# Value products of sparse attention in column tiles, two heads at a time, with the result turned back

### What does this kernel compute?

```python
def dsa_attend(q, qi, wi, qpos, k, v, ki, kpos, topk):
    logits = jax.nn.relu(jnp.einsum('bqhd,bld->bqhl', qi, ki))
    index = jnp.einsum('bqhl,bqh->bql', logits, wi)
    index = jnp.where(admissible[None], index, -jnp.inf)
    top_val, sel = lax.top_k(index, topk)
    ...
    s = jnp.einsum('bqkgd,bqnkd->bqkgn', qg, kg) * (hd ** -0.5)   # 8 heads of 64, 2 key/value heads
    p = jax.nn.softmax(s, axis=-1)
    o = jnp.einsum('bqkgn,bqnkd->bqkgd', p, vg)
    return o.reshape(b, nq, ATT_WIDTH)
```

### What was edited?

The value products of two heads, one of each key/value head, are made together. The values are now the weights (64 columns), the turned probabilities stream (128 columns), and the two heads write partitions 0 to 63 and 64 to 127 of the bank. The result comes out turned, so ScalarE copies it (`copy_attended`) and TensorE turns it back (`turn_back`) after the first steps of the next index stage. The query rows are stored so that neighbouring heads belong to different key/value heads. More heads are held in the early tiles (four up to 512 keys), four to eight places hold turned probabilities, and VectorE finishes the choice of keys ahead of the multiply by the reciprocal sums. The last block of the weight `rq` is loaded later to make room.

```diff
 def held_heads(t):
-    return 3 if keys_of(t) <= BW + P else 2
+    return 2 if keys_of(t) > BW + P else 3 if keys_of(t) > BW else 4

 def attention_order(t):
...
     for h in range(heads):
-        for g in groups:
-            order.append(("turn", h, g))
-            if last:
-                order.append(("value", *last))
-            last = (h, g)
-        if exps < min(heads, h + 2):
-            order.append(("exp", exps, 0))
-            exps += 1
+        order += [("turn", h, g) for g in groups]
+        upto = min(heads, h + 3 if h % 2 else h + 2)
+        order += [("exp", x, 0) for x in range(exps, upto)]
+        exps = max(exps, upto)
         if h + held < heads:
             order += scores(h + held)
...
+        if h % 2 and len(groups) > 1:
+            order += [("value", h // 2, g) for g in groups]
+        elif h % 2:
+            values.append(("value", h // 2, 0))
+        elif values:
+            order.append(values.pop())
+    return order + values

+        pT += [sb(f"pT{2 + i}", [P, 4, P], at=[where_slots + ((i + 1) * SLOTS - 1) * w_bytes + (KD - 1) * BW * 4])
+               for i in range(2)]
+        oT = pT[1][:].rearrange("p j n -> p (j n)")
...
# TensorE
+            def turn_back(t):
+                wait_drained(pe, ("attended", t))
+                turn_rows(("back", t), oT, heads_of(t) // 2)
...
             def index(t):
                 if 2 <= t < SAMPLE:
                     keep_busy(("index", *index_steps(t)[0], t))
+                if t >= 2:
+                    turn_back(t - 2)
...
-                    kv = h // (heads_of(t) // KVH)
-                    key = (kind, h, n, t)
+                    key, kv = (kind, h, n, t), h % KVH
...
-                            mm = pe.matmul(of(("attended", t))[:, h * HD:(h + 1) * HD],
-                                           pT[group_no[t, h, n] % 2][0:rows, j, :],
-                                           v_sb[0:rows, blk, kv * HD:(kv + 1) * HD],
-                                           start=(blk == 0), stop=last)
+                            for kv in range(KVH):
+                                mm = pe.matmul(of(("attended", t))[half_rows(kv), h * P:(h + 1) * P],
+                                               v_sb[0:rows, blk, kv * HD:(kv + 1) * HD],
+                                               place_of[t, 2 * h + kv, n][0:rows, j, :],
+                                               start=(blk == 0), stop=last)
...
# ScalarE
+            def copy_attended(t):
+                key = ("attended", t)
+                n = heads_of(t) // 2 * P
+                wait_filled(act, key)
+                act.copy(oT[:, 0:n], of(key)[:, 0:n]).then_inc(*drains(key))
...
# VectorE, end of attend(t)
-                key = ("attended", t)
-                wait_filled(dve, key)
-                dve.tensor_tensor(ao[:, 0:heads * HD].rearrange("p (h d) -> p h d", d=HD),
-                                  of(key)[:, 0:heads * HD].rearrange("p (h d) -> p h d", d=HD),
-                                  rden[:, 0:heads].unsqueeze(2).broadcast_to([P, heads, HD]), ALU.mult)\
-                   .then_inc(*drains(key))
                 if t not in (NT - 2, SAMPLE):
                     finish_choice(t + 1)
+                if t == NT - 1:
+                    split_w("rq", KD - 1)
+                key = ("back", t)
+                wait_filled(dve, key)
+                dve.tensor_tensor(ao[:, 0:heads * HD].rearrange("p (g j d) -> p j g d", g=KVH, d=HD),
+                                  of(key)[:, 0:heads * HD].rearrange("p (j g d) -> p j g d", g=KVH, d=HD),
+                                  rden[:, 0:heads].rearrange("p (j g) -> p j g", g=KVH).unsqueeze(3)
+                                  .broadcast_to([P, heads // KVH, KVH, HD]), ALU.mult)\
+                   .then_inc(*drains(key))
```

More of the change, by code:

```diff
@@ L95 @@
 BETWEEN_HEADS = {1: "kv", 5: "turn"}
-CACHED = {(NT - 2, 2): ("ci", 0), (NT - 2, 3): ("ci", 1), (NT - 1, 5): ("ck", 0)}
+CACHED = {(NT - 2, 2): ("ci", 0), (NT - 2, 3): ("ci", 1), (NT - 1, 5): ("ck", 0), (NT - 1, 7): ("ck", 1)}
 RETAINED = {(SAMPLE, 1): [("rk", 0)], (SAMPLE, 2): [("rk", 1)], (SAMPLE, 3): [("angles", 0)]}
@@ L110, in held_heads @@
 def held_heads(t):
-    return 3 if keys_of(t) <= BW + P else 2
+    return 2 if keys_of(t) > BW + P else 3 if keys_of(t) > BW else 4
 def attention_order(t):
     scores = lambda h: [("score", h, c) for c in range(len(chunks_of(t)))]
[L118 to L122, removed]
+    groups, heads, held = range(len(groups_of(t))), heads_of(t), held_heads(t)
+    order, exps, values = [step for h in range(held) for step in scores(h)] + [("exp", 0, 0)], 1, []
     if t + 2 < TILES:
@@ L148, in attention_order, with reduce_order @@
             order += [("between", *item) for item in RETAINED[t, h]]
-    return order + [("value", *last)]
+        if h % 2 and len(groups) > 1:
[5 more added lines that the diff above has]
+    return order + values
+def reduce_order(t):
+    order, work = [], t != SAMPLE and t + 1 < TILES and searched(t + 1)
+    turned, step_no = -1, 0
+    after = [("search", i, 0) for i in range(COUNTS)] + [("keep", 0, 0), ("complete", 0, 0)]
+    held, end = held_heads(t), (heads_of(t) - 1, len(chunks_of(t)) - 1)
+    for step in attention_order(t):
+        order.append(step)
+        if step[0] == "score" and step[2] == end[1] and work:
+            if step[1] >= held - 1 and step_no < len(after) - 1:
+                order.append(after[step_no])
+                step_no += 1
+            if step[1] == end[0]:
+                order += after[step_no:-1]
+                order.append(after[-1])
+    return order
 def copy_order(t):
@@ L200 @@
 WARM = 4
-FIRST_TURN = {0: (2, "iq"), NT - 1: (8, "rq")}
+FIRST_TURN = {0: (2, "iq"), NT - 1: (KD - 1, "rq")}
 SMALL = 28 + 2 * TILES
@@ L366, in hybrid_stream_step, with turned_places @@
         pT = [sb(f"pT{i}", [P, 4, P]) for i in range(2)]
+        pT += [sb(f"pT{2 + i}", [P, 4, P], at=[where_slots + ((i + 1) * SLOTS - 1) * w_bytes + (KD - 1) * BW * 4])
+               for i in range(2)]
+        oT = pT[1][:].rearrange("p j n -> p (j n)")
+        def turned_places(t):
+            size = max(len(group) for group in groups_of(t))
+            if t == SAMPLE:
+                wide = [buf[:, size * P * i:size * P * (i + 1)].rearrange("p (j n) -> p j n", n=P)
+                        for buf in (idx, work) for i in range(2)]
+                return [buf[:, 0:size, :] for buf in pT[0:2]] + wide
+            return [buf[:, size * i:size * (i + 1), :] for buf in pT for i in range(4 // size)]
         low = sb("low", [P, AH, 3])
@@ L379, in probs_of @@
                 return probs[h % 2]
-            if keys_of(t) > BW:
+            if held_heads(t) == 3:
                 n = keys_of(t)
                 return both_probs[:, h % 3 * n:(h % 3 + 1) * n]
-            return (probs[0][:, 0:BW], probs[1][:, 0:BW], probs[0][:, BW:2 * BW])[h % 3]
+            return probs[h % 2][:, h // 2 % 2 * BW:(h // 2 % 2 + 1) * BW]
         assert place[0] <= nc.sbuf_usable_end, place[0]
@@ L476, in hybrid_stream_step @@
         fg_in = sem("fg_in")
+        R_BANK = {"q": 5, "k": 6, "v": 2, "kv": 3, "out": 4, "turn_q": 0, "turn_k": 1, "scores": 7}
         uses = [0] * NB
@@ L507, in take_attention @@
             take(("attended", t), NB - 1)
+            if t == SAMPLE:
+                take(("back", t), R_BANK["out"])
         def take_rows(t):
@@ L533, in hybrid_stream_step @@
             take(("turn_aq", "A", t), among=NB - 3 if t == SAMPLE else NB - 1)
+            if t:
+                take(("back", t - 1), among=NB - 3 if t == SAMPLE else NB - 1)
         take_attention(SAMPLE)
         base_r = list(uses)
-        R_BANK = {"q": 5, "k": 6, "v": 2, "kv": 3, "out": 4, "turn_q": 0, "turn_k": 1, "scores": 7}
         base_o = [b + TILES for b in base_r]
@@ L593, in hi_no @@
             return hi_o + int(s[-1]) + 2 * t + 1
-        index_no, group_no, value_no, n, v = {}, {}, {}, 0, 0
+        index_no, place_of, frees, value_no, n, v = {}, {}, {}, {}, 0, 0
         for t in range(TILES):
@@ L600, in hybrid_stream_step, with wait_place @@
         for t in range(TILES):
[L601 to L616, removed]
+            places = turned_places(t)
+            turned = [step[1:] for step in attention_order(t) if step[0] == "turn"]
+            for i, (h, g) in enumerate(turned):
+                place_of[t, h, g] = places[i % len(places)]
+                was = turned[i - len(places)] if i >= len(places) else None
+                frees[t, h, g] = was and (t, was[0] // 2, was[1])
+            values = [step[1:] for step in attention_order(t) if step[0] == "value"]
+            for step in values[:-1]:
+                v += 1
+                value_no[(t, *step)] = v
+        def wait_place(eng, t, h, g):
+            if frees[t, h, g]:
+                eng.wait_ge(value_done, value_no[frees[t, h, g]])
+            elif t:
```

(74 more changed lines are left out.)

11 lines of the change are left out of this document (1 added, 10 removed).

### What did one profiled run look like?

The page is one execution under the profiler, slowest core; times in us unless marked ns, Lnnn a source line. Parts: engine busy times, 40 slices in busy tenths (PEclk is TensorE's granted clock), DMA queues, the critical chain, the costliest instruction groups (busy, mean ns, idle before and its releaser), DMA issues.

```text
span 829.7 us, 12299 instructions
## 1 busy us (share of the span) xinstructions
PE 766.2 (92%) x4167; PEld 641.8 (77%) x4167; DVE 484.5 (58%) x1188; ACT 337.0 (41%) x759; POOL 168.0 (20%) x361
## 2 busy tenths in 40 slices
PE   6899989899999898997999999999999999999993
PEld 5688868787878788877788887888788688888882
DVE  6543687979797897889756332323465533332244
ACT  6555565757575665667462111111245210101110
POOL 1332314131302113020203211222240111100111
PEclk9998999999999999999999999999999999999997
DMA  9620030303022010031446112222576632333431
GB/s 295 210 85 23 25 116 16 115 10 103 19 77 79 9 65 29 26 83 46 136 163 156 64 66 70 70 70 70 162 230 194 181 95 90 106 101 126 126 102 38
DMA packets 36863, 79.80 MB, mean 96 GB/s; under 512 B 13712, under 2 KB 14880, under 8 KB 35536
## 3 DMA queue, kind: packets, MB, share of 16 engines
q1 hardware_dynamic: 29968, 59.81, 23.1%
q0 software_dynamic: 6416, 19.31, 7.4%
q10 hardware_dynamic: 432, 0.09, 0.1%
HBM read 58.67 MB, written 20.53 MB: 95 GB/s over the span
## 4 chain that ended last, share of the span: by engine, by line
PE 56%; DVE 22%; DMA 6%; ACT 6%; issue 6%; POOL 2%; DVEq 0%; SPq 0%; ACTq 0%; POOLq 0%
PE bank L909 40%; DVE probs L1781 3%; PE bank L928 3%; DVE work L1632 3%; DMA xT<-turned_x 3%; DVE w_lo L1526 2%; PE bank L1086 2%; PE bank L941 2%; PE bank L1075 2%; DMA turned_x<-xT 1%; DMA stage<-in_w_out 1%; PE bank L1011 1%; DVE idx L1613 1%; DVE work L1667 1%; DVE top L1665 1%
## 5 line engine op out<-in xcount | busy, mean ns | idle before, releaser
L909 PE MATMUL bank<-w_hi,xT 128*128 128x512 f32 (+1 forms) x1040 | 335.9, 392 | 6.8 <-DVE xT L1559 4.0
L909 PEld LDWEIGHTS bank<-w_hi,xT 128*128 128x128 f32 x1040 | 194.6, 190 | 50.7 <-DMA xT<-turned_x 4.8
L909 PE MATMUL bank<-w_lo,xT 128*128 128x512 f32 (+1 forms) x520 | 200.5, 386 | 0.0
L909 PEld LDWEIGHTS bank<-w_lo,xT 128*128 128x128 f32 x520 | 99.0, 190 | 17.2
L1086 PE MATMUL bank<-v_sb,pT 128*128 128x64 f32 x648 | 87.9, 272 | 6.5 <-ACT pT L1334 6.3
L1086 PEld LDWEIGHTS bank<-v_sb,pT 128*128 128x128 f32 x648 | 81.8, 193 | 11.3 <-ACT pT L1334 10.6
L909 PE MATMUL bank<-w_hi,mT 128*128 128x512 f32 x256 | 82.9, 397 | 1.6 <-DVE w_lo L1526 1.6
L1334 ACT COPY pT<-bank 128x384 f32<-128x384 f32 (+3 forms) x108 | 50.7, 476 | 74.2 <-PE bank L1075 72.7
L1075 PE MATMUL bank<-ident,probs 128*128 128x128 f32 (+1 forms) x284 | 47.6, 280 | 17.9 <-ACT probs L1323 17.6
L909 PEld LDWEIGHTS bank<-w_hi,mT 128*128 128x128 f32 x256 | 48.1, 188 | 14.4 <-DVE w_lo L1526 3.2
L1323 ACT ACTIVATE probs<-probs,low 128x128 f32<-128x128 f32 (+7 forms) x60 | 47.9, 799 | 27.0 <-DVE low L1781 27.0
(11 more groups left out here) (231 smaller groups left out, 1246.1 us busy)
## 6 DMA issues: line engine op xcount, KB each, us to landing
xT<-turned_x SPq DMA_DIRECT2D x34, 512.0 KB, 4.0
stage<-in_w_in SPq DMA_DIRECT2D x40, 256.0 KB, 2.8
turned_x<-xT SPq DMA_DIRECT2D x9, 1024.0 KB, 5.2
xin<-in_x_prompt SPq DMA_DIRECT2D x16, 256.0 KB, 3.9
y_row<-in_x_prompt SPq DMA_DIRECT2D x16, 256.0 KB, 5.3
stage<-in_w_out SPq DMA_DIRECT2D x16, 256.0 KB, 3.0
out<-y_row POOLq DMA_DIRECT2D x16, 256.0 KB, 2.4
early<-in_w_in SPq DMA_DIRECT2D x3, 1024.0 KB, 6.8
```

Source lines behind the costliest of these rows:

```text
L909: mm = pe.matmul(out, (lo if which == 2 else hi)[:, k, :], (w_lo if which == 1 else w_hi)[slot][:, k, 0:width], start=(i == 0), stop=(i == ...
```

### How fast was the old version?

| quantity | value |
|---|---|
| time, median of 3 executions | 830.8 us (829.52 to 831.72) |
| span of the profiled execution | 829.7 us |
| TensorE matmuls busy | 766.2 us (92%) |
| TensorE weight loads busy | 641.8 us (77%) |
| VectorE busy | 484.5 us (58%) |
| ScalarE busy | 337.0 us (41%) |
| GpSimd busy | 168.0 us (20%) |
| TensorE waiting for ScalarE's exponential before turning (L1075) | 17.6 us in 25 waits |
| TensorE waiting for ScalarE's copy before value products (L1086) | 6.3 us in 10 waits |

### What was predicted before the run?

Up to about 430 us TensorE and VectorE were taken to bound the kernel in turn. Gains of 8 and 5 us, less turning back (about 4 us of transposes and a copy, partly repaid), gave net 10 us: 821 us, range 808 to 834.

### What happened to the run time?

The kernel now needs 0.72% less time.

The changed kernel takes 826.09 us (823.49 to 827.29), against 831.26 us for the kernel before, both over four executions. The ratio is 0.9928 with a 95% interval of 0.9907 to 0.995: the change saves 5 to 6 us (the medians differ by 5.2 us, the ratio gives 6.0 us). The profiled execution has a span of 825.7 us.

The account below looks back on a forecast made before the run.

Parts of the forecast that it names:

- the two halves overlap: TensorE's value products: pairs run side by side, some 0.056 us each instead of 0.10 to 0.12, giving back about 32 us.
- the weight load paces the old products: Old value products on TensorE: loading a 128-column weight, not streaming 64 columns, sets their 0.098 us each.
- most of the saving lies beside VectorE's chain: Of about 32 us of TensorE's time, most is off the path; value products hold 17 us of the chain, half goes.
- the price of turning back and of the new order: 34 transposes, about 4 us, often in TensorE's waits, and a ScalarE copy per tile; earlier choice of keys repays some.
- the 13: Gain before costs: 8 us from value products in the chain, 5 us from last tiles, sample tile and fewer waits.
- The way to the slower side: Value products without overlap: 0.111 us each, some 6 us more; with transposes and later values near 838 us; slower: chance 0.17.

### Why was the prediction right in direction and high in size?

**The main cause of the small gain is that VectorE paces the attention of the middle and late tiles as closely as TensorE does.** With three of the five search counts left out on VectorE in both kernels, the same change takes 821.81 to 799.84 us, 22 us (13 to 29 by the ratios) instead of the 5 to 6 us that it brings with the full search (831.26 to 826.09 us). VectorE's share of the chain that ended last falls from 22% to 7% with these counts left out of the kernel before. With the full search, VectorE ends a head's count every 4.17 to 4.20 us with the change, as it did every 4.17 us without it, and TensorE's wait for the exponentials, which follow VectorE's scores, grows from 17.6 to 29.8 us. Of the 27 us that the overlap of the two heads' products takes off TensorE, 11 reach the end of the kernel, and the rest of the change costs 5 of these (both measured with the overlap removed, below).

**That the two halves overlap: right.** The prediction took 0.056 us for a product. Measured: 24 start within 1.26 us, 0.055 us each, with partners 0.01 us apart. Put into one half, they took 0.111 us each. TensorE's busy time fell by 22.7 us, with about 4 us of transposes for turning back in it, so the products gave back 27 us. The forecast was 32 us, from a step of 0.05 us per product; the two figures that it had read, 0.098 and 0.056 us, give 648 x 0.042 = 27 us.

**That the weight load paces the old products: not shown.** The prediction concluded it from 0.098 us for 64 streamed columns against 0.111 us for 128, both with weights of 128 columns. With both heads in one half, 128 columns stream past weights of 64 columns and a product still takes 0.111 us. So neither half the streamed columns nor half the weight's columns alone saves much, and no run had both at 64. The saving comes from the overlap whichever of them sets the pace.

**That most of the saving lies beside VectorE's chain: right.** Two comparisons carry it. Taking the overlap away from the changed kernel cost TensorE 27 us and the kernel 11 us (834.84 us; ratios to the kernel before 1.0064 and 0.9928, so 9 to 14 us). With VectorE lighter the change brought 22 us. A third is weaker: leaving 296 of 648 products out of the kernel before took 21 us off TensorE and 1.4 us off the kernel (827.96 us), but there the granted clock also fell, from 0.988 to 0.967 in the median, so that run doesn't separate VectorE from the clock. In the changed kernel the median is 0.983. Against 0.988 that is 2 x 0.005 x 826 = 8 us more at the lower level, which I estimate at up to 4 us of TensorE's time, so the clock may hold a smaller part of the missing gain; no run measured it alone.

**The term that was mis-sized is the price of turning back and of the new order.** The prediction booked about 4 us of transposes as lying mostly in waits and partly paid for by the earlier choice of keys, and so took 10 us net out of 13. Measured, the overlap is worth 11 us (9 to 14), which agrees with the 13, but with the overlap removed the changed kernel is 5.3 us (3.6 to 7.1) slower than the one before. So the rest of the change costs about 5 us and not 3. The difference between 10 us forecast and 5 to 6 us measured is these two terms together, each about 2 us off; of the two only the 3 us lie outside the measured interval, and not by much.

**Where the trace shows it given back.** Each tile's stage ends with the turn of its query rows. Up to that turn of tile 7 the changed kernel is 6.4 us ahead, and the sample tile brings 3.8 us more, but the attention of the last prompt tile takes 5.1 us longer (55.6 against 50.5 us). With the overlap removed it takes 55.2 us, while tiles 0 to 7 take 2.2 us less than in the kernel before: the price lies in this tile, with 4.7 us of it, and not in those ahead. VectorE is busy 47.8 us of this stage instead of 44.5, since work on the second set of cached keys and a step of the choice of keys fall into it, some of which belonged to the sample tile before. From its last turn of probabilities to the query turn it is 7.8 us instead of 3.6: the values of two heads, not of one, come behind the last turn, the second set of cached keys is turned there and waits 1.06 us for its load, and after idle times of 3.3, 1.2, 2.6 and 2.3 us TensorE ran this part at its lower clock (0.51 granted from 388 to 395 us, where the kernel before had 1.00). Spare products in those gaps kept the clock up there and shortened the stage by 2.1 us, but the lower clock came in the next stage instead and the kernel took 828.42 us. That the lower clock is a cost at this place is shown; that it can be removed for a net gain is not. How the 5 us divide among the late values, the turned keys, VectorE's added work, the transposes and the clock was not measured one by one.

**The way to the slower side** was that the halves don't overlap, with 838 us, 7 us above the kernel before. The halves did overlap. The kernel in which they could not took 834.84 us, 5.3 us above the kernel before on the same chip, so the condition was the right one and its price 2 us too high.

### What carries over to other kernels?

Where two engines are about equally near the path, a saving on one of them is worth little until the other gets lighter as well: here 23 us of TensorE's busy time bought 6 us, leaving out 51 us of VectorE's work alone bought 8 us by the medians (829.7 to 821.8 us; 4 to 16 us by the ratio), and both together some 30 us. Take from the timeline the step of the other engine from one head to the next, and count a saving only as far as the engine that gets faster was the slower one in that stage. A result that comes out turned, and work done in pairs, have a price that need not be spread evenly: here it showed in the last prompt tile (4.7 us with the overlap removed) and not in the tiles before it. So look at the last stages first.

### What did the runs show that I had not expected?

With the loops exchanged, so that six products for one half are issued ahead of six for the other, the halves still overlapped: 24 products started within 1.53 us instead of the 2.56 us that they took with both heads in one half. In the sample tile, a timeline of that kernel where the heads' operands have different names:

```profile
416.36 0.39 PE L943 MATMUL bank<-w_hi,xT 128*128 128x512 f32 x1
416.68 0.54 PE L1127 MATMUL bank<-pT,v_sb 128*64 128x128 f32 x3
416.95 0.32 PE L1127 MATMUL bank<-idx,v_sb 128*64 128x128 f32 x1
417.06 0.27 PE L1127 MATMUL bank<-pT,v_sb 128*64 128x128 f32 x1
417.12 0.27 PE L1127 MATMUL bank<-idx,v_sb 128*64 128x128 f32 x1
```

The first product of the second head (`idx`) starts 0.27 us after the first of the first head, after three of its six, and the two then alternate. So, as the trace records it, products for different halves need not start in the order in which they are issued. The Trainium skill, "TensorE: Matmul & The Clock Gate", Part 3, section The mechanism, states that matmuls start and end in strict program order; these records differ, and the length of the whole group bears them out.

Making TensorE's stream shorter can lower its clock. In the kernel before with 296 of 648 products left out the mean granted clock was 0.953 to 0.976 over ten executions, against 0.985 to 0.994 for the kernel before, and in the changed kernel the end of the last prompt tile ran at 0.51.
